# Four more raw weight buffers in the attention's memory, and fourteen unread products around its first turns, in a two-layer decoder step on eight cores

## The chip, the cores and the metric

The kernel runs on 8 cores of one Trainium2 chip. The time is the device time of the slowest core in microseconds. Each core has TensorE (PE), VectorE (DVE), ScalarE (ACT), GpSimd (POOL) and SyncE (SP), and 16 DMA engines that move data between HBM and the core's own memory. Cores 0 to 3 are one die, 4 to 7 the other. The cores share no data: each one computes 64 of the 512 positions of the prompt (even cores with two sample requests beside them) and reads all weights.

## The reference

Two layers over a prompt of 512 positions and 8 sample requests of 4 positions, with d = 1024:

```python
# layer 0
h = rms_norm(x, g); a_in, q, k, v, fg = split(h @ w_in)          # q, k normed per head, 8 heads of 64
a_out = silu(layer_norm(causal_conv31(glu(a_in))))
att   = softmax(q k^T * scale + f_q - f_k, causal) v             # samples: over 256 cached rows too
x = x + concat(a_out, att) @ w_out
x = x + relu(rms_norm(x, g) @ w_up)**2 @ w_down                  # hidden 4096
# layer 1
u, v = split(gelu(rms_norm(x, g) @ w_in_c)); v = layer_norm(v)
x = x + (u * (tril(w_s) v + b_s)) @ w_out_c
x = x + relu(rms_norm(x, g) @ w_up)**2 @ w_down
```

## The kernel before, in words

Each engine has its program written out by hand, with semaphores between them. A core holds a tile of 128 rows for its own positions; for layer 0's keys and values it also works on all 512 positions (4 tiles).

**The stream of weights.** All weights lie in HBM as 180 blocks of 128 x 1024 floats in the order of use, and SP loads them two at a time, a pair of 1 MB (`weights(p)`, L338). Pairs 0 to 3 are the convolution's branch, 4 and 5 the keys, 6 and 7 the queries, 8 and 9 the values, 10 to 13 the output projection, 14 to 29 the first MLP's way up, 30 to 45 its way down, 46 to 57 the gating layer, 58 to 89 the second MLP. The raw pairs go round 7 buffers in turn (`w_raw`, `PAIR_SLOTS`): SP waits for pair p-7 to be used before it issues pair p, and it issues in order. `w_in` counts the landings, and `w_used` the blocks that PE is done with.

**The split.** Most weights are used as two rounded parts. ACT copies a raw pair to `w_hi` (L834, five buffers from block 32 on), DVE subtracts it and leaves the rest, `w_lo`, in the raw buffer's own place (L1096). PE then makes three products for each 512 columns (`three`, L454 to L456): hi by hi, hi by lo, lo by hi. The output projections' first halves are used as they are (`native`, L706). ACT and DVE run in program order, and the splits stand at fixed places in it (`hi_upto(b)` and `lo_upto(b)`: all splits up to block b, now), some eight blocks ahead of their use.

**Between two stages** (`norm_x`) PE's product is added to x by DVE (L1364), turned by PE (`turn_x`, L724), rounded to `x_hi` by ACT (L1004), and `x_lo` is made by DVE (L1373). ACT makes `x_hi` only after a `hi_upto` that reaches up to twelve blocks on, and DVE makes `x_lo` only after its own `lo_upto`; PE needs both for the next products with x. In an MLP, ACT makes each group of 512 hidden columns (L1025, L1029), PE turns it (`turn_a`, L750).

**The attention.** PE makes the scores of 8 heads one after the other (L569 to L572, three banks), DVE finds each row's maximum (L1280), ACT the exponentials with their sums (L947), DVE scales them (L1285). PE turns a head's probabilities (`turn_p(n)`, L587), ACT copies the turned ones (`copy_p`, L955), PE multiplies by v (`values(p)`, L602). The first turn also waits for the sixth head's exponentials, and turn n >= 2 waits for the copy of turn n-2. After the first values PE turns the gathered pages of cached keys (`turn_page`, L615): it waits once for `pages_in`, that is for all eight gathers, four of keys (kc) and four of values (vc), 256 KB each, which POOL issues (L398) once the blocks of v's weights are used. While PE waits at the very start of the kernel, it makes products of a matrix of ones that nobody reads (`keep_warm(n)`, L436 to L439; FILL is 7).

**Memory.** The raw buffers are taken first. Behind them, regions are used again from stage to stage: the hidden activations a_hi and a_lo of the MLPs lie where x, h and the probabilities of the attention lay, x_hi, v1, u1, gated and others over the attention's smaller tiles.

## Time and profile before

| what | value |
|---|---|
| time, median of 3 runs | 393.31 us (392.11 to 393.42) |
| the profiled execution: its time | 392.97 us |
| its span, slowest core (5) | 391.1 us |
| spans of the cores | 381.2 to 391.1 us |
| PE busy on core 5 | 365.9 us, 94% |
| DVE, ACT, POOL busy | 76%, 65%, 6% |
| DMA moved | 103.91 MB, mean 266 GB/s |
| idle of ACT ahead of the splits L834, put down to DMA | 29.7 us |

The time of an execution is its slowest core's span and some 2 us around it. Ends of matmuls are modelled, so PE counts as busy where it is pipelined; what PE loses is seen in the idle time before its instructions. An fp32 product of the turns, of the pages and of the products of ones shows as two records.

### The profile page before, as it was taken

How to read it: one execution, taken by the hardware profiler on the slowest of the kernel's cores; microseconds unless marked ns; L12 is line 12 of the kernel's file. 1: busy time of each engine (PE TensorE's matmuls, PEld its weight loads, DVE VectorE, ACT ScalarE, POOL GpSimd, SP SyncE). 2: the span in 40 equal slices, each digit the busy share in tenths (PEclk: the TensorE clock that was granted, in tenths of full speed). 3: DMA queues.
4: the chain of work that ended last, by engine and by line, in shares of the span. 5: the costliest groups of instructions: out<-in, count | busy, mean ns of one | idle time of the engine just before them, and what ended most of it. 6: DMA issues, size and time to landing. Idle time of an engine off the chain costs nothing.

```text
span 391.1 us, 4726 instructions; the slowest of 8 cores (381.2 to 391.1 us)
## 1 busy us (share of the span) xinstructions
PE 365.9 (94%) x1748; PEld 284.2 (73%) x1748; DVE 296.1 (76%) x407; ACT 253.4 (65%) x304; POOL 24.7 (6%) x38
## 2 busy tenths in 40 slices
PE   7789999999869999999999989887998999999996
PEld 7687786678656557788878867665676788888885
DVE  1677999997583557987879849758579888888772
ACT  2654633273345847988896675678696998885660
POOL 6003400001710000000000000000000000000000
PEclk9999999999959999999999999999999999999999
DMA  8999986702980149999999999999799999999960
GB/s 196 277 335 334 322 97 203 257 27 109 260 248 3 54 162 321 309 321 348 333 338 350 337 344 333 304 347 339 254 308 310 274 321 325 344 345 334 341 236 27
DMA packets 16278, 103.91 MB, mean 266 GB/s; under 512 B 2240, under 2 KB 2504, under 8 KB 4736
## 3 DMA queue, kind: packets, MB, share of 16 engines
q1 hardware_dynamic: 14544, 98.65, 77.5%
q0 software_dynamic: 1552, 4.41, 4.4%
q10 hardware_dynamic: 160, 0.56, 0.5%
q8 instruction: 14, 0.23, 0.2%
q14 instruction: 8, 0.07, 0.1%
HBM read 102.34 MB, written 1.27 MB: 265 GB/s over the span
## 4 chain that ended last, share of the span: by engine, by line
PE 56%; DVE 14%; DMA 14%; ACT 8%; issue 4%; SPq 3%; another core or an unknown queue 1%; ACTq 0%; DVEq 0%
PE ps L454 14%; PE ps L456 14%; PE ps L455 14%; DMA w_raw<-in_w 14%; DVE w_lo L1096 4%; ACT w_hi L834 4%; PE ps L706 4%; DVE conv L1179 3%; PE ps L750 2%; DVE x_lo L1373 1%; PE ps L602 1%; ACT x_hi L1004 1%; PE ps L569 1%; PE ps L587 1%
## 5 line engine op out<-in xcount | busy, mean ns | idle before, releaser
L1096 DVE TENSOR_TENSOR w_lo<-w_raw,w_hi 128x2048 fp32r<-128x2048 f32 x78 | 177.0, 2289 | 32.5 <-ACT w_hi L834 32.2
L834 ACT ACTIVATE w_hi<-w_raw 128x2048 fp32r<-128x2048 f32 x78 | 148.2, 1914 | 35.5 <-DMA w_raw<-in_w 29.7
L454 PE MATMUL ps<-w_hi,x_hi 128*128 128x512 f32 x160 | 65.1, 407 | 6.8 <-DVE x_lo L1373 4.2
L456 PE MATMUL ps<-w_hi,x_lo 128*128 128x512 f32 x160 | 63.3, 396 | 0.0
L455 PE MATMUL ps<-w_lo,x_hi 128*128 128x512 f32 x160 | 63.2, 395 | 0.0
L454 PE MATMUL ps<-w_hi,a_hi 128*128 128x512 f32 x128 | 51.1, 399 | 1.9 <-DVE w_lo L1096 1.9
L456 PE MATMUL ps<-w_hi,a_lo 128*128 128x512 f32 x128 | 50.7, 396 | 0.0
L455 PE MATMUL ps<-w_lo,a_hi 128*128 128x512 f32 x128 | 50.6, 395 | 0.0
L454 PEld LDWEIGHTS ps<-w_hi,x_hi 128*128 128x128 f32 x160 | 30.1, 188 | 15.7 <-DVE w_lo L1096 5.4
L456 PEld LDWEIGHTS ps<-w_hi,x_lo 128*128 128x128 f32 x160 | 30.1, 188 | 7.1
L455 PEld LDWEIGHTS ps<-w_lo,x_hi 128*128 128x128 f32 x160 | 30.1, 188 | 6.2
L1179 DVE SCALAR_TENSOR_TENSOR conv<-glu,vec,conv 128x128 f32<-128x128 f32 x120 | 33.2, 346 | 0.0
L454 PEld LDWEIGHTS ps<-w_hi,a_hi 128*128 128x128 f32 x128 | 24.1, 188 | 7.9 <-DVE w_lo L1096 2.4
L456 PEld LDWEIGHTS ps<-w_hi,a_lo 128*128 128x128 f32 x128 | 24.0, 188 | 5.8
L455 PEld LDWEIGHTS ps<-w_lo,a_hi 128*128 128x128 f32 x128 | 24.1, 188 | 5.6
L454 PE MATMUL ps<-w_hi,h_hi 128*128 128x512 f32 x64 | 25.5, 398 | 0.0
L456 PE MATMUL ps<-w_hi,h_lo 128*128 128x512 f32 x64 | 25.3, 396 | 0.0
L455 PE MATMUL ps<-w_lo,h_hi 128*128 128x512 f32 x64 | 25.3, 395 | 0.0
L447 PE MATMUL ps<-xg,w_raw 128*128 128x158 f32 x128 | 18.6, 300 | 3.9 <-DMA w_raw<-in_w 3.2
L447 PEld LDWEIGHTS ps<-xg,w_raw 128*128 128x128 f32 x128 | 17.4, 189 | 4.6 <-DMA w_raw<-in_w 3.6
L1373 DVE SCALAR_TENSOR_TENSOR x_lo<-ps,vec,x_hi 128x128 fp32r<-128x128 f32 x24 | 6.8, 344 | 11.4 <-ACT x_hi L1004 11.4
L706 PE MATMUL ps<-w_raw,merged 128*128 128x512 f32 x32 | 14.6, 599 | 0.0
(225 smaller groups left out, 449.4 us busy)
## 6 DMA issues: line engine op xcount, KB each, us to landing
w_raw<-in_w SPq DMA_DIRECT2D x89, 1024.0 KB, 9.3
xT<-in_x SPq DMA_DIRECT2D x4, 512.0 KB, 9.4
cst<-in_cst SPq DMA_DIRECT2D x1, 1376.5 KB, 25.1
w_raw<-in_w SPq DMA_DIRECT2D x2, 512.0 KB, 6.8
ws<-in_ws POOLq DMA_DIRECT2D x1, 512.0 KB, 6.5
sgu_g<-in_sgu_g POOLq DMA_DIRECT2D x1, 512.0 KB, 7.6
sgu_b<-in_sgu_b POOLq DMA_DIRECT2D x1, 512.0 KB, 8.3
x<-in_xt ACTq DMA_DIRECT2D x1, 512.0 KB, 3.4
```

Source lines behind the costliest of these rows:

```text
L447: mm = pe.matmul(out, w[:, k, :], xg[:, k, :], start=(k == 0), stop=(k == KT - 1))
L454: pe.matmul(out, hi, to_hi, start=first, stop=False)
L455: pe.matmul(out, hi, to_lo, start=False, stop=False)
L456: return pe.matmul(out, lo, to_hi, start=False, stop=last)
L569: pe.matmul(out, q[:, n, :], k[:, n // 2, :], start=(q is qz_hi and k is kn_hi), stop=False, skip_group_check=True)
L587: mm = pe.transpose(ps[:, 6 + n % 2, P * t:P * t + P], prob[:, n, P * t:P * t + P], ident)
L706: mm = pe.matmul(ps[:, banks[group], :], merged[:, k, :], raw(b)[:, G * kk:G * kk + G], start=(k == 0), stop=False)
L750: mm = pe.transpose(ps[:, BANK_A[g % 2], P * t:P * t + P], a_tok[:, g % 2, P * t:P * t + P], ident)
L834: act.activation(w_hi[hi_slot[m]][:, :, :], w_raw[:, n // 2 % PAIR_SLOTS], ACT.Copy).then_inc(hi_done, 2)
L1096: dve.tensor_tensor(w_lo[:, n // 2 % PAIR_SLOTS], w_raw[:, n // 2 % PAIR_SLOTS], w_hi[hi_slot[m]][:, :, :].bitcast(F32), ALU.subtract).the ...
L1179: it = dve.scalar_tensor_tensor(out=dst, in0=src, scalar=tap, in1=dst, op0=ALU.mult, op1=ALU.add)
L1373: dve.scalar_tensor_tensor(out=x_lo[:, k, :], in0=ps[:, banks[j], P * (k % 4):P * (k % 4) + P], scalar=column(gain + k), in1=x_hi[:, k, :] ...
```

## The change

Four buffers of a pair each join the 7 raw ones, in memory that is free for a while: one (`AFTER_V`) over the second half of the rounded h once the values' weights are used, one (`AFTER_SCORES`) over what the scores have read, one (`AFTER_SAMPLES`) over the gathered pages once the samples' values are made, one (`AFTER_VALUES`) over v once all values are made and the outputs k, the forget values and v are stored. They are first taken by pairs 17, 18, 21 and 22 (`JOINS`). Two serve once, `AFTER_VALUES` is not loaded again from pair 38 on, `AFTER_SCORES` stays to the end. To free this memory the probabilities are cut into two tiles of four heads, the tile junk moves over relu and a_tok, y over merged, and the store of v gets a semaphore of its own, for which SP and POOL wait. `keep_warm` writes the last quarter of its bank instead of the first, and is called with 7 ahead of the first turn of probabilities and again behind the second.

```diff
@@ -67,10 +67,13 @@
 
 FROM_X = [(g, half * GB // 2 + n) for half in range(2) for g in range(2) for n in range(GB // 2)]
 FIRST_DONE = FROM_X.index((0, GB - 1)) + 1
+LAST_IN_VALUES = B_SV // 2 - 8
 FIRST_MORE = B_UP0 + 4
 NATIVE = (range(B_Q, B_V), range(B_OUT, B_OUT + GB), range(B_SO, B_SO + GB))
 SPLIT_PAIRS = [b for b in range(B_SPLIT, BLOCKS, 2) if not any(b in native for native in NATIVE)]
 PAIR_SLOTS = 7
+AFTER_SCORES, AFTER_V, AFTER_SAMPLES, AFTER_VALUES = range(PAIR_SLOTS, PAIR_SLOTS + 4)
+JOINS = {17: AFTER_V, 18: AFTER_SCORES, 21: AFTER_SAMPLES, 22: AFTER_VALUES}
 HI_SLOTS = 4
 AHEAD = 8
 WARM, FILL = 29, 7
...
@@ -129,8 +132,8 @@
 
 
         ring = where[0]
-        w_raw = sb("w_raw", [P, PAIR_SLOTS, 2, BW])
-        w_lo = sb("w_lo", [P, PAIR_SLOTS, 2, BW], F32R, at=ring)
+        homes = [ring + 8 * BW * s for s in range(PAIR_SLOTS)]
+        where[0] += 8 * BW * PAIR_SLOTS
         w_hi = [sb(f"w_hi{s}", [P, 2, BW], F32R) for s in range(HI_SLOTS)]
         vec = sb("vec", [P, V_N])
         cst = sb("cst", [P, K_N])
...
@@ -161,13 +164,14 @@
         vc = sb("vc", [P, REQ, PAGES, H * HD], at=zone_a + 4 * REQ * PAGES * H * HD)
         zone_b = where[0]
         h_hi = sb("h_hi", [P, KT, S], F32R)
-        prob = sb("prob", [P, H, S], at=zone_b)
+        prob_last = sb("prob_last", [P, H // 2, S], at=zone_b)
         zone_c = where[0]
         kn_hi = sb("kn_hi", [P, PAIRS, S], F32R)
         kn_lo = sb("kn_lo", [P, PAIRS, S], F32R)
         zone_e = where[0]
         k_sq = sb("k_sq", [P, 2, H * HD])
         k_tok = sb("k_tok", [P, QT, H * HD])
+        prob_first = sb("prob_first", [P, H // 2, S], at=zone_e)
         kcT = sb("kcT", [P, REQ, PAIRS, NEWC], at=zone_e)
         pT_odd = sb("pT_odd", [P, 2, S], at=zone_e + 4 * REQ * PAIRS * NEWC)
         assert zone_e + 4 * REQ * PAIRS * NEWC + 4 * 2 * S <= where[0]
...
@@ -224,18 +228,28 @@
         assert zone_c <= where[0] - 3 * 4 * D and where[0] <= zone_e
         x_hi = sb("x_hi", [P, KT, P], F32R)
         x_lo = sb("x_lo", [P, KT, P], F32R)
+        zone_r = where[0]
         relu = sb("relu", [P, 2, G])
         a_tok = sb("a_tok", [P, 2, G])
+        home_values = where[0]
+        assert home_values == zone_v
         v1 = sb("v1", [P, D])
         u1 = sb("u1", [P, D])
-        junk = sb("junk", [P, D])
+        home_scores = where[0]
+        where[0] += 8 * BW
+        assert home_scores == zone_v + 4 * QT * H * HD
+        junk = sb("junk", [P, D], at=zone_r)
+        gated = sb("gated", [P, D])
         bs = sb("bs", [P, H])
-        gated = sb("gated", [P, D])
-        y = sb("y", [P, D])
+        y = sb("y", [P, D], at=zone_x)
 
         assert where[0] <= zone_end
         w_hi.append(sb("w_hi4", [P, 2, BW], F32R))
 
+        homes += [home_scores, zone_b + 8 * BW, zone_a + 8 * BW, home_values]
+        w_raw = [sb(f"w_raw{s}", [P, 2, BW], at=at) for s, at in enumerate(homes)]
+        w_lo = [sb(f"w_lo{s}", [P, 2, BW], F32R, at=at) for s, at in enumerate(homes)]
+
         ps = ctx.enter_context(nc.psum_tensor("ps", [P, 8, 512], F32))
         ident = cst[:, AT["id"]]
 
...
@@ -283,16 +297,29 @@
         ws_ok, mix_done, g_done, g_turned, gh_done = (sem("ws_ok"), sem("mix_done"), sem("g_done"), sem("g_turned"),
                                                       sem("gh_done"))
         stored, mix_stored, chunk_stored = sem("stored"), sem("mix_stored"), sem("chunk_stored")
-        MIX_STORES = 2 + REQ
+        MIX_STORES = 1 + REQ
         KEY_STORES = 2
 
+        slot, earlier, loads = [], [], []
+        queue = [(None, s) for s in range(PAIR_SLOTS)]
+        for p in range(BLOCKS // 2):
+            if p in JOINS:
+                queue.insert(0, (None, JOINS[p]))
+            before, s = queue.pop(0)
+            earlier.append(before)
+            loads.append(slot.count(s) + 1)
+            slot.append(s)
+            once = s == AFTER_V or s == AFTER_SAMPLES
+            if not once and not (s == AFTER_VALUES and p >= LAST_IN_VALUES):
+                queue.append((p, s))
+
         def raw(b):
-            return w_raw[:, b // 2 % PAIR_SLOTS, b % 2, :]
+            return w_raw[slot[b // 2]][:, b % 2, :]
 
         def raw_in(b):
             if b == 0:
                 return w_first, 16
-            return w_in[b // 2 % PAIR_SLOTS], 16 * (b // 2 // PAIR_SLOTS + 1)
+            return w_in[slot[b // 2]], 16 * loads[b // 2]
 
         def order_of(b):
 
...
@@ -337,17 +367,28 @@
         def _(sp):
             def weights(p):
 
-                if p >= PAIR_SLOTS:
-                    b = 2 * (p - PAIR_SLOTS) + 1
+                s = slot[p]
+                if earlier[p] is None:
+                    if s == AFTER_SCORES:
+                        sp.wait_ge(s_done, H)
+                    elif s == AFTER_V:
+                        sp.wait_ge(w_used, used(B_V + GB - 1))
+                    elif s == AFTER_SAMPLES:
+                        sp.wait_ge(spv_done, 1)
+                    elif s == AFTER_VALUES:
+                        sp.wait_ge(pv_done, PAIRS)
+                        sp.wait_ge(kv_stored, 16 * KEY_STORES)
+                        sp.wait_ge(v_stored, 16)
+                else:
+                    b = 2 * earlier[p] + 1
                     if b < B_SPLIT:
                         sp.wait_ge(tile_done, b + 1)
                     else:
                         sp.wait_ge(w_used, used(b))
-                sp.dma_start(w_raw[:, p % PAIR_SLOTS], i["w"][p].rearrange("p (b c) -> p b c", b=2))\
-                  .then_inc(w_in[p % PAIR_SLOTS], 16)
+                sp.dma_start(w_raw[s][:, :, :], i["w"][p].rearrange("p (b c) -> p b c", b=2)).then_inc(w_in[s], 16)
 
             def first_block(b, done):
-                sp.dma_start(w_raw[:, 0, b], i["w"][0][:, BW * b:BW * b + BW]).then_inc(done, 16)
+                sp.dma_start(w_raw[0][:, b, :], i["w"][0][:, BW * b:BW * b + BW]).then_inc(done, 16)
 
             def x_tiles(g):
                 sp.dma_start(xT[:, 2 * g:2 * g + 2, :], i["x"][:, 2 * g:2 * g + 2, :]).then_inc(x_in[g], 16)
...
@@ -415,7 +456,7 @@
                 for n in range(REQ * PAGES):
                     gather(buf[:, n // PAGES, n % PAGES, :], i[name], n, pages_in)
             pool.wait_ge(v_ok, QT)
-            store(o["v"], v_nat[:, QT - 1, :])
+            store(o["v"], v_nat[:, QT - 1, :], v_stored)
 
             pool.wait_ge(s_done, H)
             pool.dma_start(ws[:, :, :], i["ws"]).then_inc(sgu_in, 16)
...
@@ -436,7 +478,7 @@
             def keep_warm(n):
 
                 for _ in range(n):
-                    pe.matmul(ps[:, 3, 0:P], ones[:, :], ones[:, :], start=True, stop=True)
+                    pe.matmul(ps[:, 3, 384:S], ones[:, :], ones[:, :], start=True, stop=True, skip_group_check=True)
 
             def features(b, out):
 
...
@@ -670,8 +712,10 @@
                     mm = pe.matmul(ps[:, bank, 0:P], ones[:, :], src[:, c, :], start=(c == 0), stop=(c == CT - 1))
                 mm.then_inc(done, 1)
 
+            keep_warm(FILL)
             turn_p(0)
             turn_p(1)
+            keep_warm(FILL)
             for p in range(PAIRS):
                 if p < PAIRS - 1:
                     turn_p(2 * p + 2)
```

Left out are the places where `w_raw[:, b // 2 % PAIR_SLOTS]` becomes `w_raw[slot[b // 2]]` and `prob[:, n, :]` becomes `prob(n)`.

SP's loads of weight pairs, from pair 1 on, before (the number behind w_raw is the tile's; one tile holds all 7 buffers; `x79` are pairs 11 to 89):

```order
L346 DMA w_raw_49<-in_w 128x2048 x4
L367 DMA cst_56<-in_cst 128x2753
L346 DMA w_raw_49<-in_w 128x2048 x2
L346 DMA w_raw_49<-in_w 128x2048 [waits tile_done] x4
L346 DMA w_raw_49<-in_w 128x2048 [waits w_used] x79
```

The same queue now, from pair 14 on (w_raw0 to w_raw6 are the old buffers, w_raw7 `AFTER_SCORES`, w_raw8 `AFTER_V`, w_raw9 `AFTER_SAMPLES`, w_raw10 `AFTER_VALUES`):

```order
L388 DMA w_raw0_133<-in_w 128x2048 [waits w_used]
L388 DMA w_raw1_134<-in_w 128x2048 [waits w_used]
L388 DMA w_raw2_135<-in_w 128x2048 [waits w_used]
L388 DMA w_raw8_141<-in_w 128x2048 [waits w_used]
L388 DMA w_raw7_140<-in_w 128x2048 [waits s_done]
L388 DMA w_raw3_136<-in_w 128x2048 [waits w_used]
L388 DMA w_raw4_137<-in_w 128x2048 [waits w_used]
L388 DMA w_raw9_142<-in_w 128x2048 [waits spv_done]
L388 DMA w_raw10_143<-in_w 128x2048 [waits v_stored,kv_stored,pv_done]
L388 DMA w_raw5_138<-in_w 128x2048 [waits w_used]
L388 DMA w_raw6_139<-in_w 128x2048 [waits w_used]
L388 DMA w_raw0_133<-in_w 128x2048 [waits w_used]
```

The fourth and fifth of these rows are pairs 17 and 18, which now wait for the values' weights and for the scores; pair 19 stands behind them with the wait that pair 17 had; the eighth and ninth are pairs 21 and 22.

PE from the end of the last head's scores to the third turn of probabilities, before (ps is the accumulator, cst holds the mask and the identity, the waits are for semaphores):

```order
L569 MATMUL ps<-kn_lo,qz_hi 128x512
L569 MATMUL ps<-kn_hi,qz_lo 128x512
L571 MATMUL ps<-f_k,f_q 128x512
L572 MATMUL ps<-cst 128x128
L587 MATMUL ps<-cst,prob 128x128 [waits exp_done,p_ok]
L587 MATMUL ps<-cst,prob 128x128 x3
L587 MATMUL ps<-cst,prob 128x128 [waits smp_ok,p_ok]
L587 MATMUL ps<-cst,prob 128x128 x3
L587 MATMUL ps<-cst,prob 128x128 [waits p_copied,p_ok]
L587 MATMUL ps<-cst,prob 128x128 x3
```

And now:

```order
L611 MATMUL ps<-kn_hi,qz_lo 128x512
L613 MATMUL ps<-f_k,f_q 128x512
L614 MATMUL ps<-cst 128x128
L481 MATMUL ps<-ones 128x128 x7
L629 MATMUL ps<-cst,prob_first 128x128 [waits exp_done,p_ok]
L629 MATMUL ps<-cst,prob_first 128x128 x3
L629 MATMUL ps<-cst,prob_first 128x128 [waits smp_ok,p_ok]
L629 MATMUL ps<-cst,prob_first 128x128 x3
L481 MATMUL ps<-ones 128x128 x7
L629 MATMUL ps<-cst,prob_first 128x128 [waits p_copied,p_ok]
L629 MATMUL ps<-cst,prob_first 128x128 x3
```

The seven products of ones stand once ahead of the wait for the sixth head's exponentials, and once between the second and the third turn; nothing else moved.

## Rows read from the trace of the kernel before

**Rows 1.** The cores: span and mean granted clock of PE.

```profile
core 0: 387.3 us, clock 0.987
...
core 5: 391.1 us, clock 0.987
```

**Rows 2.** Core 5, busy us of each engine, PE clock and DMA by stretch.

```profile
120.00:130.00 10.00, 10.00 (x93) 6.69 (x90) 2.45 (x11) 5.45 (x12) 0.00 (x0) 1.00 0.01 2
...
240.00:260.00 20.00, 17.78 (x79) 14.08 (x78) 15.03 (x12) 11.51 (x15) 0.00 (x0) 1.00 1.00 321
...
340.00:360.00 20.00, 20.00 (x92) 16.18 (x91) 16.14 (x11) 15.50 (x12) 0.00 (x0) 1.00 0.99 335
```

**Rows 3.** The SP queue's own waits: us in total, times, longest.

```profile
SPq L346 <- PE ps L706: 53.6, 4, 42.4
```

**Rows 4.** The chain that ended last, from 219 us: start, us, what.

```profile
221.98 9.34 DMA w_raw<-in_w
```

**Rows 5.** Core 5, PE's timeline: start, us, what [idle before <-releaser].

```profile
201.70 0.66 PE L750 MATMUL ps<-cst,a_tok 128*128 128x128 f32 x4 [0.69 <-ACT a_tok L1029]
...
232.94 0.40 PE L455 MATMUL ps<-w_lo,a_hi 128*128 128x512 f32 x1
...
233.17 0.40 PE L456 MATMUL ps<-w_hi,a_lo 128*128 128x512 f32 x1
...
235.50 0.50 PE L454 MATMUL ps<-w_hi,a_hi 128*128 128x512 f32 x1 [1.94 <-DVE w_lo L1096]
...
255.21 0.47 PE L454 MATMUL ps<-w_hi,x_hi 128*128 128x512 f32 x1 [2.22 <-DVE x_lo L1373]
```

**Rows 6.** Core 5, ACT and DVE ahead of PE's row at 235.50.

```profile
229.14 1.92 ACT L834 ACTIVATE w_hi<-w_raw 128x2048 fp32r<-128x2048 f32 x1 [1.13 <-DMA w_raw<-in_w]
...
232.12 1.13 DVE L1373 SCALAR_TENSOR_TENSOR x_lo<-ps,vec,x_hi 128x128 fp32r<-128x128 f32 x4 [5.05 <-ACT x_hi L1004]
```

**Rows 7.** Core 0, PE's waits from 180 to 260 us.

```profile
PE ps L454 <- DVE w_lo L1096: 2.0, 1, 2.0
...
PE ps L454 <- DVE x_lo L1373: 1.8, 1, 1.8
```

**Rows 8.** Core 5, what DMA moved from 160 to 260 us.

```profile
DMA packets 4592, 33.47 MB, mean 335 GB/s; under 512 B 510, under 2 KB 510, under 8 KB 510
```

**Rows 9.** Core 0, busy time and granted clock from 250 to 255 us.

```profile
250.00:255.00 5.00, 5.00 (x16) 3.92 (x17) 2.75 (x4) 0.98 (x3) 0.00 (x0) 0.66 1.01 338
```

**Rows 10.** Core 5, PE's first products, the seven of 128 columns.

```profile
10.87 1.72 PE L439 MATMUL ps<-ones 128*128 128x128 f32 x14
```

**Rows 11.** Core 5, DVE and PE in the attention.

```profile
108.18 0.69 DVE L1280 TENSOR_REDUCE soft<-ps 128x1 f32<-128x512 f32 x1 [3.57 <-remote]
...
109.83 1.94 PE L587 MATMUL ps<-cst,prob 128*128 128x128 f32 x8 [3.86 <-ACT prob L947]
...
112.69 1.94 PE L587 MATMUL ps<-cst,prob 128*128 128x128 f32 x8 [0.93 <-ACT pT_even L955]
...
116.47 3.21 PE L615 MATMUL ps<-cst,kc 128*128 128x128 f32 x16
```

**Rows 12.** Core 0, PE in the attention.

```profile
109.49 1.12 PE L587 MATMUL ps<-cst,prob 128*128 128x128 f32 x8 [1.96 <-ACT pT_even L955]
...
112.33 1.97 PE L615 MATMUL ps<-cst,kc 128*128 128x128 f32 x8
```

**Rows 13.** The gathers: core 5's last issue; core 0's landings and who waited.

```profile
105.02 0.95 POOL L398 DMA_INDIRECT vc<-in_cache_v,idx  x1 [0.27 <-issue]
...
DMA to landing us min/median/max: 4.5/5.3/6.0
...
  PEld ps L615: 0.5, 1
```

**Rows 14.** Core 5, what DMA moved from 97 to 101 us, and its queue.

```profile
DMA packets 122, 0.87 MB, mean 217 GB/s; under 512 B 16, under 2 KB 16, under 8 KB 16
...
q1 hardware_dynamic: 122, 0.87, 79.6%
```

More of the change, by code:

```diff
@@ L243, in ident_of @@
             return cst[0:n, AT["id"].start:AT["id"].start + n]
-        w_first, w_in = sem("w_first"), [sem(f"w_in{s}") for s in range(PAIR_SLOTS)]
+        w_first, w_in = sem("w_first"), [sem(f"w_in{s}") for s in range(len(homes))]
         hi_done, lo_done, w_used = sem("hi_done"), sem("lo_done"), sem("w_used")
@@ L263, in build @@
         k_turned, k_hi, k_lo = sem("k_turned"), sem("k_hi"), sem("k_lo")
-        kv_stored = sem("kv_stored")
+        kv_stored, v_stored = sem("kv_stored"), sem("v_stored")
         v_ok = sem("v_ok")
@@ L302, in block_at, with prob @@
             return SPLIT_PAIRS[n]
+        def prob(n):
+            return (prob_first, prob_last)[n // (H // 2)][:, n % (H // 2), :]
         hi_slot, hi_taken = [], []
@@ L321, in lo_of @@
         def lo_of(b):
-            return w_lo[:, b // 2 % PAIR_SLOTS, b % 2, :]
+            return w_lo[slot[b // 2]][:, b % 2, :]
         def used(b):
@@ L425, in _ @@
             pool.wait_ge(kv_stored, 16 * KEY_STORES)
+            pool.wait_ge(v_stored, 16)
             pool.wait_ge(w_used, used(B_UP0 - 1))
@@ L586, in turn_p @@
                 for t in range(QT):
-                    mm = pe.transpose(ps[:, 6 + n % 2, P * t:P * t + P], prob[:, n, P * t:P * t + P], ident)
+                    mm = pe.transpose(ps[:, 6 + n % 2, P * t:P * t + P], prob(n)[:, P * t:P * t + P], ident)
                 mm.then_inc(p_turned, 1)
@@ L833, in hi_upto @@
                             act.wait_ge(w_used, used(block_at(hi_taken[m]) + 1))
-                        act.activation(w_hi[hi_slot[m]][:, :, :], w_raw[:, n // 2 % PAIR_SLOTS], ACT.Copy).then_inc(hi_done, 2)
+                        act.activation(w_hi[hi_slot[m]][:, :, :], w_raw[slot[n // 2]][:, :, :], ACT.Copy).then_inc(hi_done, 2)
                     split[0] += 2
@@ L946, in _ @@
                 act.wait_ge(max_done, n + 1)
-                act.activation(prob[:, n, :], ps[:, 4 + n % 3, :], ACT.Exp, bias=soft[:, 0, n:n + 1],
+                act.activation(prob(n), ps[:, 4 + n % 3, :], ACT.Exp, bias=soft[:, 0, n:n + 1],
                                accum_out=soft[:, 1, n:n + 1]).then_inc(exp_done, 1)
@@ L1091, in lo_upto @@
                             dve.wait_ge(hi_done, split_made(n + e))
-                            dve.tensor_tensor(w_lo[:, n // 2 % PAIR_SLOTS, e], raw(n + e), hi_of(n + e).bitcast(F32),
+                            dve.tensor_tensor(lo_of(n + e), raw(n + e), hi_of(n + e).bitcast(F32),
                                               ALU.subtract).then_inc(lo_done, 1)
@@ L1095, in lo_upto @@
                         dve.wait_ge(hi_done, split_made(n))
-                        dve.tensor_tensor(w_lo[:, n // 2 % PAIR_SLOTS], w_raw[:, n // 2 % PAIR_SLOTS],
+                        dve.tensor_tensor(w_lo[slot[n // 2]][:, :, :], w_raw[slot[n // 2]][:, :, :],
                                           w_hi[hi_slot[m]][:, :, :].bitcast(F32), ALU.subtract).then_inc(lo_done, 2)
@@ L1284, in softmax_scale @@
                 seq.link(dve.reciprocal(soft[:, 2, n:n + 1], soft[:, 1, n:n + 1]))
[L1285 removed]
+                dve.tensor_scalar(prob(n), prob(n), soft[:, 2, n:n + 1], None, ALU.mult).then_inc(p_ok, 1)
             def sample_prep():
```

1 line of the change is left out of this document (removed).

## The prediction

> **What bounds the kernel now.** I read the cores first [rows 1]: core 5 is the slowest with 391.1 us, core 0 is the slowest of the other die with 387.3 us. Then the busy time by stretch [rows 2]: in the attention the DMA engines stand still (0.01 of 120 to 130 us, 2 GB/s), from 240 to 260 us they are full (1.00) while PE is busy for 17.78 of 20 us, and from 340 to 360 us both are full. So there are three regimes: PE, ACT and DVE in turn in the attention, DMA and PE in the first MLP and the gating layer, PE alone at the end. The waits of the SP queue tell why DMA stands still: one load of a weight pair waited 42.4 us for the first products of the output projection [rows 3], since a pair's load waits until the pair seven before it is used.
>
> The chain that ended last has DMA links in the middle of the kernel, one of 9.34 us from 221.98 us on [rows 4]. PE itself sits idle at three places before 260 us [rows 5]: 0.69 us before the turn of the last hidden group (201.70 us), 1.94 us at 235.50 us for w_lo, 2.22 us at 255.21 us for x_lo. What stands behind them is one pattern: ACT in program order must split weight pairs that have not landed (1.13 us of waiting for DMA ahead of the split at 229.14 us) before it may make x_hi, and DVE then waits 5.05 us for x_hi and only after x_lo makes the next w_lo [rows 6]. Core 0 shows 2.0 and 1.8 us at the same places [rows 7].
>
> **The four buffers.** They remove nothing and add no bytes: the loads of pairs 17, 18, 21 and 22 no longer wait for pair p-7. Pair 17 goes out when the values' weights are used, 18 when the last scores are made. SP is in order, so 19 still waits for the pair that 17 waited for; 20 follows, and then 21 and 22 at once, since their waits have long ended. Two buffers are used once, one until pair 38's turn, one stays: pair p waits for p-11 first, for p-9 from 31 on, for p-8 after 48.
>
> A pair is 1.049 MB; at the 335 GB/s of the stretch from 160 to 260 us [rows 8] that is 3.13 us. PE needs 12 products at 0.23 us between starts (232.94 to 233.17, rows 5), 2.8 us a pair, and a turn (0.66 us in the row at 201.70) at each second pair while it makes the hidden layer. So in the first MLP DMA is the slower one, and before and after the change alike pairs land in the full stretch 3.13 us apart. The change moves all these landings ahead by a lead: at least the 2 pairs moved while DMA stood still, 6.3 us, at most 4 pairs, 12.5 us. What PE could gain is its three stalls. Counted from the last start plus 0.23 us to the next start the middle one is 235.50-233.40 = 2.10 us, 0.16 us more than its idle column (the modelled end of a product lies later than the next one may start); with the same 0.16 us the others are 0.85 and 2.38 us. The sum is 5.3 us on core 5. The lead is larger even at its lower bound, and a buffer's round of nine pairs, 9 x 2.8 = 25.2 us, holds the 9.34 us of a DMA link [rows 4], ACT's split (1.92 us, rows 6) and DVE's behind it. Would the next link hold PE at the same place? At 235.50 it would not: x_hi could start when its turn is made, some 3 us ahead of now. At 255.21 DVE has two more w_lo between x and x_lo, so up to 0.5 us may stay, a guess. I take 5.3 us, with 3.5 us as the lower bound (idle column less that rest and the first stall), 5.6 as the upper. After 260 us PE waits for chains of x, relu and the gates, not for a landing, and the last stage is PE alone, so a later lead is worth nothing. On core 0 the two stalls make 3.8 us and twice 0.16, 4.1 us. Besides, its granted clock is 0.66 from 250 to 255 us [rows 9], right behind its stall: 0.34 of full speed short over 5 us is 1.7 us of PE's time, of which I take 1.5. So 5.6 us, with 4.1 as the lower bound.
>
> **The seven products, twice.** Fourteen records, seven products, took 1.72 us near the start [rows 10]. On core 5 PE is idle 3.86 us ahead of the first turns, because DVE could read the sixth head's scores only at 108.18 us, 3.57 us after it was ready for them [rows 11]. The first seven lie in that idle time. During it the granted clock fell to 1.2 GHz: eight records of a turn take 1.94 us there, and 1.12 us on core 0 at 2.4 GHz [rows 11, 12]. If the clock stays up, turns 0 and 1 end at 110.9 us and the second seven at 112.6 us, about when ACT's copy lets turn 2 start now (112.69). So the second costs nothing either, and turns 2 and 3 give back 1.94-1.12 = 0.8 us, the first values behind them, slow in the same way, I take as 0.9 us, the pages (3.21 us now) as 0.6 us: 2.3 us. If the clock still falls in the 2.2 us of idle time that are left, the second seven cost up to 1.9 us: bounds -2.3 and +1.9. On core 0 PE waits 1.96 us between turn 1 and turn 2 at full clock; 2 x 1.72 us go into 1.96 us, so turn 2 comes 1.5 us later.
>
> **What the early loads take.** PE may turn the first page of keys only when all eight gathers have landed. On core 0 it already waits 0.5 us for the last gather, so they end at 112.3 us [rows 12, 13]; on core 5 the last one is issued at 105.02 us, and with core 0's 5.3 us lands at 110.3 us, 6.2 us ahead of the pages at 116.47 [rows 11, 13]. Pair 17 is now in front of them, and pair 18 among them. From 97 to 101 us DMA moved 0.87 MB, 217 GB/s, and all of it on queue 1, which carries the weights [rows 14]; at 335 GB/s 0.47 MB more would fit. So pair 17 delays the gathers by (1.05-0.47)/0.335 = 1.7 us (0 to 3.1), pair 18 by 3.1 us (0 to 3.1), since a weight row is 8 KB and a gathered row 2 KB and both sit in the same engines. I take 4.8 us, bounds 0 and 6.2.
> The Trainium skill (DMA: Bandwidth & Descriptors, Queues, rings and completion order) says that each DMA engine takes turns between its queues, a packet at a time, so the gathers would move beside pair 17. The rows neither bear it out nor refute it: from 97 to 101 us only queue 1 moved though a gather had been issued. By that rule the delay is nearer to 1 us, which is the second rival.
>
> **The sum.** Core 0: 387.3 - 5.6 + 4.8 = 386.5 us; the 1.5 us of the products lie inside the 4.8, since turn 2 and the pages wait behind each other. Core 5: the pages could start at 114.7 us, the gathers land at 115.1: 391.1 - 5.3 - 1.4 - 0.6 = 383.8 us. So the other die's core 0 ends last, 386.5 us. The profiled execution took 392.97 us for a span of 391.1, 1.9 us around it: 388.4 us. The median of the runs shown, 393.31, is 0.3 us above that execution, within their spread. I say 388.4.
> The wait added on SP for the last scores has only pairs 18 and later behind it, and they were not issued before 138 us anyway. The moved store of v has its own semaphore; the gathers ahead of it are as before. The other moved buffers (y, junk, the probabilities in halves) add no instruction and no wait.
>
> **Rivals.** (1) The forecast: stalls gone, gathers late, 386.5 to 390 us. 0.50.
> (2) The stalls go and the gathers aren't late, by the rule above or because their 5 us is their own latency. Core 0 then pays 1.5 us: 387.3-5.6+1.5 = 383.2, core 5 391.1-5.3-2.3 = 383.5 us; 385.4 us. For it: DMA had free slots before the first gather moved. Against: the wait of 0.5 us for the last gather on core 0. 0.22.
> (3) The stalls are not the loads' but the order on ACT and DVE: x_hi stands behind splits whatever lands. Then only attention terms are left: core 0 387.3+4.8 = 392.1, 394.0 us, or with little delay 391.5. Against: ACT's wait before these splits is named DMA. 0.08.
> (4) Slower. On core 5 the 3.57 us that DVE waited for scores that PE had made fall in the stretch of the gathers, and POOL waited for the same signal. If that hold lasts as long as the gathers are moving, it grows by their delay, 4.8 to 6.2 us; then core 5 has 391.1-5.3+6.2 = 392.0 and, with the second seven at the low clock, 393.9 us; 395.8 us. It decides once the hold grows by more than 5.3+2.3 = 7.6 us, or 5.3 with the clock low. For it: the hold is there only while DMA is full; against: from 200 to 260 us DMA is full and nothing is held. 0.20, half of it still faster.
>
> Faster by over 0.5% (what a measurement can tell from no change; under 391.3 us) is (1), (2) and half of (4): 0.82. Within 0.5%: half of (3), a quarter of (4): 0.10. Slower: the rest, 0.08. The range goes from (2) to the upper part of (4), 385 to 392 us.
>
> **What would show it.** Landed pairs 17 and 18 before 115 us; no DMA wait ahead of ACT's splits from 190 to 260 us, and no idle PE over 0.5 us at the three places; PE's first page later on core 0 by about 5 us, with the gathers named as what ended the wait; the last stage as long as before. It is wrong if the stalls stay, if the hold on DVE grows past 7 us, or if the slowest core is again 5 with its low clock.

## The result: 0.4% faster, and the slowest core has changed dies

The changed kernel took 390.90 us in the median of 7 runs (390.04 to 392.33), the kernel before 393.31 us on the same chip (391.78 to 394.06). The ratio is 0.9956, with a 95% interval from 0.9936 to 0.9976. So it is faster: by 2.4 us (0.6%) by the medians and by 0.4% by the ratio, whose interval has the 0.5% in it that I had set as what can be told from no change. The forecast was 4.9 us. Some executions of every kernel, on the chips of the experiments above all, had some cores at a lower granted clock for a long stretch; the ratios with an interval leave these out, the medians don't.

The cores of the changed kernel, with the median of each die, beside [rows 1]; the profiled execution took 390.9 us.

```profile
core 0: 385.6 us, clock 0.991
core 1: 389.1 us, clock 0.987
core 2: 388.2 us, clock 0.987
...
core 5: 383.9 us, clock 0.996
...
die 0 (median of its cores): 387.1 us, clock 0.989
die 1 (median of its cores): 384.0 us, clock 0.998
```

Before, these medians were

```profile
die 0 (median of its cores): 384.1 us, clock 0.997
die 1 (median of its cores): 390.2 us, clock 0.989
```

Cores 4 to 7 gained 6.2 us and cores 0 to 3 lost 3.0, so the slowest core of the profiled execution is no longer 5 but 1. In the seven executions a core of 0 to 3 ended last four times, cores 2 and 4 together twice, and core 7 once. The rest of this section says where, by the starts of four kinds of work: the first scores, the first output projection, x's first sum, and x's first sum in the gating layer, called the gating layer's x below. "Attention" is the time from the first of these to the second. Differences are after minus before, in us:

| | first scores at | attention | x's first sum to the gating layer's x | span |
|---|---|---|---|---|
| core 0 | 96.9, 94.7 | 34.3, 40.8: +6.5 | 142.4, 136.5: -5.9 | -1.7 |
| core 1 | 94.3, 97.1 | 32.7, 41.8: +9.1 | 140.4, 136.6: -3.8 | +7.9 |
| core 2 | 96.0, 95.7 | 32.7, 42.1: +9.4 | 140.7, 136.6: -4.1 | +4.7 |
| core 5 | 95.9, 96.8 | 39.2, 36.8: -2.4 | 142.2, 136.6: -5.6 | -7.2 |

The last stage, from the gating layer's x to the end of the last sum, is unchanged at 100.6 us. The first scores start at 94.3 to 97.0 us before and at 94.6 to 98.0 us after, anywhere in that range on any core, so the change isn't behind these differences.

**The stalls are gone.** Core 5 by stretches of 20 us, columns as in [rows 2]. From 200 to 260 us PE is busy for 59.2 us, before for 19.31 + 18.07 + 17.78 = 55.2 us. Before, the first two stretches, then all three after the change:

```profile
200.00:220.00 20.00, 19.31 (x86) 15.34 (x85) 17.50 (x11) 13.93 (x11) 0.00 (x0) 1.00 1.00 342
220.00:240.00 20.00, 18.07 (x80) 14.32 (x79) 13.85 (x12) 14.93 (x13) 0.00 (x0) 1.00 0.99 344
```

```profile
200.00:220.00 20.00, 20.00 (x88) 16.13 (x87) 15.54 (x9) 15.86 (x10) 0.00 (x0) 1.00 1.00 340
220.00:240.00 20.00, 20.00 (x89) 16.17 (x88) 17.88 (x13) 14.92 (x14) 0.00 (x0) 1.00 1.00 345
240.00:260.00 20.00, 19.20 (x85) 15.21 (x84) 14.13 (x15) 14.47 (x21) 0.00 (x0) 1.00 1.00 331
```

What ended ACT's waits on core 5 from 180 to 260 us names the cause. Before:

```profile
ACT w_hi L834 <- DMA w_raw<-in_w: 15.9, 13, 2.2
```

and after the change, where no DMA is named and ACT waits for PE to have used a block:

```profile
ACT w_hi L878 <- PE ps L498: 8.9, 11, 0.9
```

**Cores 0 to 3 wait for the gathers.** PE on core 1: the seven products twice, turns 0 and 1, turns 2 and 3, the values, then the pages of keys, 6.20 us of idle time in front of them, where before core 0 had 0.5 us [rows 13] and core 1 none. (A row of eight turned probabilities is two turns of four products, and the sixteen of the pages are four pages: a transpose shows as one record and not as two, as was said above. Only the products of ones and of the values show two.)

Before, where the pages follow the values at once:

```profile
107.96 1.09 PE L602 MATMUL ps<-pT_even,v_nat 128*64 128x128 f32 x16
108.98 1.09 PE L615 MATMUL ps<-cst,kc 128*128 128x128 f32 x8
```

And after:

```profile
106.68 1.73 PE L481 MATMUL ps<-ones 128*128 128x128 f32 x14
108.25 1.04 PE L629 MATMUL ps<-cst,prob_first 128*128 128x128 f32 x8
109.12 1.73 PE L481 MATMUL ps<-ones 128*128 128x128 f32 x14
110.68 1.04 PE L629 MATMUL ps<-cst,prob_first 128*128 128x128 f32 x8
111.65 1.09 PE L644 MATMUL ps<-pT_even,v_nat 128*64 128x128 f32 x16
118.94 3.83 PE L657 MATMUL ps<-cst,kc 128*128 128x128 f32 x16 [6.20 <-DMA vc<-in_cache_v,idx]
```

The four gathers of values on core 1, from issue to landing, before and after:

```profile
DMA to landing us min/median/max: 4.8/5.0/5.2
```

```profile
DMA to landing us min/median/max: 8.8/10.2/12.8
```

The slowest one takes 12.8 - 5.2 = 7.6 us longer. On core 0 it takes 11.0 instead of 6.0, on core 2 12.3 instead of 5.6. The wait costs more than itself: during it the granted clock falls, and the four pages, sixteen products, then take 3.83 us. Core 1 by 5 us:

```profile
110.00:115.00 5.00, 2.75 (x32) 2.33 (x30) 5.00 (x21) 1.09 (x3) 0.00 (x0) 1.00 1.02 300
115.00:120.00 5.00, 1.06 (x5) 1.06 (x6) 1.24 (x5) 0.00 (x0) 0.00 (x0) 0.70 1.01 310
120.00:125.00 5.00, 5.00 (x37) 4.44 (x35) 0.00 (x0) 3.73 (x7) 0.00 (x0) 0.62 0.43 166
```

Core 1's +9.1 us are +1.0 from the first scores to turn 2 (the products), +6.2 from there to the first page (gathers) and +1.8 from there to the samples' scores (clock).

**Cores 4 to 7 wait little for them.** Ahead of their first page cores 4 to 7 sit idle for 1.82, 0, 1.73 and 0.49 us, cores 0 to 3 for 4.80, 6.20, 6.02 and 5.27. Core 4, whose clock stayed up:

```profile
117.12 1.09 PE L657 MATMUL ps<-cst,kc 128*128 128x128 f32 x8 [1.82 <-DMA vc<-in_cache_v,idx]
```

Core 5, the rows that answer to [rows 11]:

```profile
107.38 1.73 PE L481 MATMUL ps<-ones 128*128 128x128 f32 x14
110.66 1.07 PE L629 MATMUL ps<-cst,prob_first 128*128 128x128 f32 x8 [1.55 <-ACT prob_last L991]
111.56 1.73 PE L481 MATMUL ps<-ones 128*128 128x128 f32 x14
113.53 1.12 PE L629 MATMUL ps<-cst,prob_first 128*128 128x128 f32 x8 [0.24 <-ACT pT_even L999]
...
115.60 1.10 PE L657 MATMUL ps<-cst,kc 128*128 128x128 f32 x8
```

The turns take 1.07 and 1.12 us instead of 1.94: the clock stayed up. The hold on DVE is still there (2.79 us of idle time ahead of the sixth head's maximum, 3.57 before). I read it as a hold of the signal that the scores are made, since the SP queue and POOL see it as well; SP waits for that signal before it issues pair 18. Its waits from 100 to 115 us, on core 1 and on core 5:

```profile
SPq L388 <- PE ps L614: 8.8, 1, 8.8
```

```profile
SPq L388 <- remote: 11.3, 1, 11.3
```

So pair 18 goes out 12.3 us after the first scores on core 5 and 9.8 us after them on core 1. The rows show a second reason why this die waits less: its PE comes to the pages later. Counted from the first scores PE is ready for them at 15.7 us on cores 0 to 3 and at 17.3 to 18.8 us on cores 4 to 7, where the hold stands ahead of or between their turns. The pages then start at 20.5 to 21.9 us on cores 0 to 3 and at 19.1, 18.8, 19.2 and 19.3 us on cores 4 to 7. So the gathers were late on the die with the hold too, 1.2 to 2.8 us less than on the other where PE waited for them. Their landings on this die are not in the trace.

### The profile page after: what moved, and what is told of

Its sections match the earlier page's. It is cut to its first block, busy times and chain, and to the rows that moved or that the text cites. A ratio compares the mean times of both kernels' runs of the same rounds, so it can differ in the third digit from the quotient of the medians.

```text
span 389.1 us, 4784 instructions; the slowest of 8 cores (383.6 to 389.1 us)
## 1 busy us (share of the span) xinstructions
PE 368.9 (95%) x1776; PEld 289.4 (74%) x1776; DVE 293.9 (76%) x407; ACT 252.6 (65%) x304; POOL 25.8 (7%) x38
## 4 chain that ended last, share of the span: by engine, by line
PE 63%; DVE 12%; DMA 10%; ACT 5%; issue 4%; SPq 3%; POOL 2%; ACTq 0%; DVEq 0%
PE ps L496 17%; PE ps L498 17%; PE ps L497 17%; DMA w_raw<-in_w 7%; DVE w_lo L1140 4%; PE ps L750 4%; DMA vc<-in_cache_v,idx 3%; DVE conv L1223 3%; ACT w_hi L878 2%; PE ps L794 2%; DVE x_lo L1417 1%; POOL kc L439 1%; PE ps L657 1%; SPq L394 1%; POOL vc L439 1%
## 5 line engine op out<-in xcount | busy, mean ns | idle before, releaser
L878 ACT ACTIVATE w_hi<-w_raw 128x2048 fp32r<-128x2048 f32 x78 | 146.4, 1911 | 17.7 <-DMA w_raw<-in_w 9.0
L1223 DVE SCALAR_TENSOR_TENSOR conv<-glu,vec,conv 128x128 f32<-128x128 f32 x120 | 33.2, 344 | 0.0
L489 PE MATMUL ps<-xg,w_raw 128*128 128x158 f32 x128 | 20.3, 318 | 1.8 <-DVE xg L1149 1.6
L489 PEld LDWEIGHTS ps<-xg,w_raw 128*128 128x128 f32 x128 | 19.1, 204 | 2.5 <-DVE xg L1149 2.0
L481 PE MATMUL ps<-ones 128*128 128x128 f32 x100 | 14.5, 313 | 2.2 <-POOL ones L422 2.2
L481 PEld LDWEIGHTS ps<-ones 128*128 128x128 f32 x100 | 14.1, 228 | 2.2 <-POOL ones L422 2.2
```

Source lines behind the costliest of these rows:

```text
L481: pe.matmul(ps[:, 3, 384:S], ones[:, :], ones[:, :], start=True, stop=True, skip_group_check=True)
L489: mm = pe.matmul(out, w[:, k, :], xg[:, k, :], start=(k == 0), stop=(k == KT - 1))
L878: act.activation(w_hi[hi_slot[m]][:, :, :], w_raw[slot[n // 2]][:, :, :], ACT.Copy).then_inc(hi_done, 2)
L1223: it = dve.scalar_tensor_tensor(out=dst, in0=src, scalar=tap, in1=dst, op0=ALU.mult, op1=ALU.add)
```

## The experiments

Theory A: pairs 17 and 18 beside the gathers take back, on the die without the hold, what the landings give. Theory B: it is the fourteen products that cost the rest.

The experiments ran on three chips (1 to 4, 5 to 8 and 9 to 12 on one each), with runs of the kernel before on each. There the granted clock of pairs of cores also fell to about 0.8 for long stretches of dense work behind the attention; it fell in every one of these kernels at some time, so their whole times scatter by 1% and more. I therefore read the attention in the profile first and the whole time second. The whole times that the expectations name for numbers 1 to 4 were reckoned from the chip of the result, where the kernel before took 393.31 us; on the first of these three it took 398.19, and none of the four came into theory A's range (number 1 fell into theory B's). What decides between the theories is the attention.

**1. The products alone**, put into the kernel before:

```diff
+            keep_warm(FILL)
             turn_p(0)
             turn_p(1)
+            keep_warm(FILL)
```

> The kernel before with nothing but the two calls of seven unread products (and their place in the bank). Theory A (the early pairs stand in front of the gathers and take back the gain; the products are nearly free): PE's turns 2 and 3 come 1.5 us later on cores 0 to 3, while cores 4 to 7, which end last, keep the full clock in the attention and gain 2 us: 391 to 392.5 us. Theory B (the products take the gain back, 2 x 1.72 us on PE): 394.5 to 397 us, all cores later.

Measured: 396.51 us (394.01 to 399.23), the kernel before 398.19 (396.83 to 405.87). Attention 33.6 to 33.7 us on cores 0 to 3, 35.4, 36.9, 35.2 and 36.9 on cores 4 to 7.

**2. The buffers alone**, the changed kernel without the products:

```diff
-            keep_warm(FILL)
             turn_p(0)
             turn_p(1)
-            keep_warm(FILL)
```

> The changed kernel without the fourteen products. Theory A: the first page on cores 0 to 3 still waits for the gathers, 8 us behind the first values, and all cores' clock is low again in the attention: 389.5 to 392.5 us. Theory B: 386 to 388 us.

Measured: 396.66 us (394.97 to 398.54). Attention 40.4 to 41.2 us on cores 0 to 3; 39.6, 39.4, 36.8 and 38.5 on cores 4 to 7. The wait is there without one product; core 2's PE:

```profile
109.64 1.09 PE L644 MATMUL ps<-pT_even,v_nat 128*64 128x128 f32 x16
117.32 3.83 PE L657 MATMUL ps<-cst,kc 128*128 128x128 f32 x16 [6.59 <-DMA vc<-in_cache_v,idx]
```

From x's first sum at the end of the first MLP to the gating layer's x it takes 61.3 us on all cores, with the products alone 63.4 to 66.4. The wait without a product speaks against B.

**3. Pairs 17 and 18 behind the gathers** (18 follows 17 on the queue):

```diff
                     elif s == AFTER_V:
                         sp.wait_ge(w_used, used(B_V + GB - 1))
+                        sp.wait_ge(pages_in, 16 * 2 * REQ * PAGES)
```

> The changed kernel, but SP waits for all eight gathers before it issues pair 17, so pairs 17 and 18 come behind them. Theory A: the gathers land as before the change, the first page isn't waited for, DMA stands still long enough afterwards for both pairs, and the 3.8 to 5.5 us between x's first sum and the gating stage stay: 386 to 388 us, die 4 to 7 the slower one again. Theory B: 390 to 391.5 us, as the change. A third, that the lead needs pair 17 early: the idle times of PE at the three places come back in part, 389 to 391 us.

Measured: 395.01 us (393.0 to 396.21). Attention 33.6 to 33.7 us on cores 0 to 3; from the first MLP's x to the gating layer's 61.3 us, as in the changed kernel. Both gains at once, which is A's case. Core 2, its gathers of values and its pages:

```profile
DMA to landing us min/median/max: 5.2/5.5/5.9
```

```profile
111.45 1.09 PE L645 MATMUL ps<-pT_even,v_nat 128*64 128x128 f32 x16
112.48 1.09 PE L658 MATMUL ps<-cst,kc 128*128 128x128 f32 x8
```

**4. Only pair 18 behind them**: the same wait in the branch for AFTER_SCORES.

```diff
                     if s == AFTER_SCORES:
                         sp.wait_ge(s_done, H)
+                        sp.wait_ge(pages_in, 16 * 2 * REQ * PAGES)
```

> The changed kernel, but only pair 18 waits for the gathers; pair 17 goes out early. Theory A, with its prices for the two pairs apart (about 3 us each at 335 GB/s): on cores 0 to 3 the gathers land 3 to 4 us after the time of the kernel before and some 4 us ahead of the changed one: 387.5 to 389.5 us. If it is pair 17 alone that blocks them, 390 to 391; if pair 18 alone, 386 to 388. Theory B: 390 to 391.5 us.

Measured: 393.46 us (393.39 to 393.59). Attention 39.1 (its clock fell), 35.4, 35.7 and 35.1 us on cores 0 to 3. Core 2:

```profile
DMA to landing us min/median/max: 8.3/8.9/9.7
```

```profile
115.55 1.09 PE L658 MATMUL ps<-cst,kc 128*128 128x128 f32 x8 [2.02 <-DMA vc<-in_cache_v,idx]
```

This prices each pair. The longest of the four landings, as the median over cores 0 to 3: 5.75 us before, 9.1 with pair 17 alone, 12.25 in the changed kernel. Pair 17 costs the gathers 3.4 us, and pair 18 behind it 3.1. The first and the last of these are from the chip of the result; on the chip of number 4 it was 5.55 us in number 1 and 12.1 in number 2, so 3.55 and 3.0. By the whole time number 4 is ahead of number 3, although its attention is longer: at this scatter the whole times can't rank the two.

**5 and 6. The changed kernel and number 3 again, side by side.**

> The changed kernel as it is, beside the kernel before and the next three kernels on one chip. Theory A (pairs 17 and 18 ahead of the gathers take back most of what the landings give) expects again an attention of 40.5 to 42 us on cores 0 to 3 (32.7 to 34.3 before) and a stretch from x's first sum to the gating layer's x of 136.5 us wherever the clock stays up (140.4 to 142.4 before), so 0.5 to 3 us less than the kernel before. Theory B (the fourteen products cost the rest) expects an attention of at most 35.5 us on cores 0 to 3, and no wait for gathers there.

> The kernel with pairs 17 and 18 behind the gathers once more, now beside the changed kernel on the same chip. Theory A: the attention of cores 0 to 3 is 33.6 us against 40.5 to 42 in the changed kernel, the stretch behind it the same 136.5 us at full clock in both; cores 4 to 7 stay at 35.3 to 36.9. Since the slowest core is of cores 0 to 3 in the changed kernel and could then be any core, 3 to 5 us less than the changed kernel. Theory B: within 1 us of the changed kernel.

Measured: 394.06 us (392.37 to 399.0) and 391.67 us (387.82 to 398.27), the kernel before 397.54 (395.42 to 398.43, 11 runs). The changed kernel is 3.5 us under the kernel before by the medians, but all 11 executions of the latter had cores 0 to 3 at a granted clock of 0.95 to 0.98, so this is no price of the change. Number 3's order is worth 2.4 us more by the medians and 4.5 by the fastest runs (3 to 5 expected). The place of the hold was a miss: on this chip it sits on cores 0 to 3, and the roles of the dies are swapped. In the changed kernel cores 4 to 7 now wait for gathers (3.34 to 6.36 us, attention 38.5 to 42.2 us) and cores 1 to 3 do not (35.3 to 36.9). Core 0 is of the die with the hold and waited 3.35 us all the same, its clock fell, and its attention took 39.9 us: the hold doesn't always spare a core. With pairs 17 and 18 behind them the attention is 33.6 to 33.7 and 35.2 to 36.9. SP's wait followed it: 8.8 us on core 5, and on core 1 of the changed kernel

```profile
SPq L388 <- remote: 11.4, 1, 11.4
```

**7. Pairs 15 and 16 behind the gathers too.**

```diff
+                if p == 15:
+                    sp.wait_ge(pages_in, 16 * 2 * REQ * PAGES)
```

> The changed kernel with the wait for the gathered pages ahead of pair 15, so that pairs 15 to 18 all go out behind the gathers. If the 5 us of a gather from issue to landing and the hold of 3 to 3.6 us on DVE (maximum of the sixth head, cores 4 to 7) come from the weights that move beside the gathers: gathers land in 3 to 4 us, the hold falls under 1.5 us, and the attention is 33 us on cores 0 to 3 and 33 to 34 on cores 4 to 7, against 33.6 and 35.3 to 36.8 with pairs 17 and 18 alone behind them. If they are the gathers' own: 5 us and 3 us as before, the attention 33.6 and 35.3 to 36.9. The stretch behind the attention is 136.5 us at full clock either way, since four pairs still fit between the gathers and the output projection.

Measured: 391.79 us (387.42 to 392.86). The landings became shorter, the hold did not. Core 5's gathers of values and core 1's maximum:

```profile
DMA to landing us min/median/max: 3.9/4.4/4.5
```

```profile
108.98 0.69 DVE L1326 TENSOR_REDUCE soft<-ps 128x1 f32<-128x512 f32 x1 [2.82 <-PE ps L616]
```

Part of the gathers' 5 us is the weights beside them (number 6 has 5.7 us at most on core 5), but no PE waits for it. The hold has the same length with weights moving beside the gathers or not. In the result, too, core 5's DVE took the sixth head's maximum 4.7 us after PE had made its scores, where it had been 4.8 us, though the gathers took longer. So rival 4's mechanism, that it lasts as long as the gathers move, falls. Attention 35.3 to 36.9 and 33.6 to 33.7 us, as in number 6.

**8. A lead of two pairs**, number 3 with

```diff
-JOINS = {17: AFTER_V, 18: AFTER_SCORES, 21: AFTER_SAMPLES, 22: AFTER_VALUES}
+JOINS = {17: AFTER_V, 18: AFTER_SCORES}
```

> The kernel with pairs 17 and 18 behind the gathers, and the two buffers for pairs 21 and 22 left out: a lead of two pairs, 6.3 us, in place of four. The forecast's sum held that two pairs are already more than the three stalls of 5.3 us: then the stretch from x's first sum to the gating layer's x is 136.5 to 137.5 us at full clock, as with four. If the stalls need the longer lead (landings late by more than the idle time of PE shows, since DMA is the slower one from 200 to 260 us), it is 138 to 140 us.

Measured: 392.98 us (389.56 to 396.64). On cores 4 and 5, whose clock stayed up, the stretch took 136.8 and 136.9 us, against 136.5 with four pairs. The lead of two does nearly all of it.

**9 to 12. The products, each set alone, none and both**, all with pairs 17 and 18 behind the gathers. Number 9 has the upper line, 11 the lower, 10 neither, 12 both:

```diff
+            keep_warm(FILL)
             turn_p(0)
             turn_p(1)
+            keep_warm(FILL)
```

> Pairs 17 and 18 behind the gathers, and of the products only the seven ahead of the first turn. If the first seven keep the clock up on the die whose DVE is held and the second seven only fill time, then the held die keeps its attention of 35.3 to 36.9 us and the other die comes down from 33.6 to 32.7 us, as in the kernel before. If it is the second seven that keep the clock up (idle time ahead of turn 2), the clock falls there and the held die goes up to 36.5 to 38.5 us.

> Pairs 17 and 18 behind the gathers, and no products: the four buffers alone, without what their loads took from the gathers. The held die pays what the clock costs, 37 to 39 us of attention as in the kernel before, the other die is at 32.7 us in place of 33.6. Against the same kernel with both products 1 to 2 us more where the held die is the slowest, within 1 us where it isn't. The theory that the products are a cost everywhere expects less time than with them.

> Pairs 17 and 18 behind the gathers, and only the seven products behind the second turn. If the clock falls in the idle time ahead of the first turn (3.86 us on core 5 of the kernel before), these seven run at the low clock on the held die: attention 38 to 40 us there, 33.6 on the other die. If it falls only behind the turns: 35.3 to 36.9 us, as with both.

> The same with both sets of products once more, as the measure for the three above on this chip: attention 33.6 us on the die that isn't held and 35.3 to 36.9 on the held one, 136.5 us from x's first sum to the gating layer's x at full clock, 4 to 6 us less than the kernel before.

Measured, times in us; the kernel before took 394.69 (391.98 to 402.57, 11 runs):

| | median, fastest | attention, cores 0 to 3 | attention, cores 4, 5, 6, 7 (held) |
|---|---|---|---|
| none | 395.45, 393.14 | 32.7 to 34.3 | 38.5, 39.0, 36.8, 38.2 |
| first seven | 396.65, 386.68 | 32.7 to 33.7 | 35.4, 39.2, 36.7, 38.1 |
| second seven | 392.12, 385.99 | 32.7 to 33.2 | 36.9, 38.0, 35.3, 38.0 |
| both | 394.36, 385.87 | 33.6 | 35.4, 36.9, 35.2, 36.8 |

The ratio to the kernel before is 0.984 (0.978 to 0.989) with the first, 0.983 (0.977 to 0.989) with the second and 0.999 (0.994 to 1.005) with none. With both there is no such ratio, as a single execution, 385.87 us, ran without a lower clock; number 12's expectation of 4 to 6 us less than the kernel before came to 0.3 us by the medians and 6.1 by the fastest. The kernel with none has cores at a lower clock in the last stage (111.3 us of it on cores 0 and 1 against 100.6), so its 0.999 is no price for the products; the attention is. Core 0 without products:

```profile
320.00:340.00 20.00, 20.00 (x87) 16.71 (x85) 14.95 (x9) 14.14 (x14) 0.00 (x0) 0.81 1.00 299
```

Core 5's turns from 0 and from 2 on, with the first seven alone (the clock falls ahead of turn 2), the second alone (it falls ahead of turn 0, and the products pay), and both:

```profile
109.34 1.06 PE L630 MATMUL ps<-cst,prob_first 128*128 128x128 f32 x8 [1.53 <-ACT prob_last L991]
112.21 1.94 PE L630 MATMUL ps<-cst,prob_first 128*128 128x128 f32 x8 [1.80 <-ACT pT_even L999]
```

```profile
109.50 1.55 PE L630 MATMUL ps<-cst,prob_first 128*128 128x128 f32 x8 [2.39 <-ACT prob_last L991]
110.84 2.91 PE L482 MATMUL ps<-ones 128*128 128x128 f32 x14
113.59 1.04 PE L630 MATMUL ps<-cst,prob_first 128*128 128x128 f32 x8
```

```profile
109.27 1.07 PE L630 MATMUL ps<-cst,prob_first 128*128 128x128 f32 x8 [1.54 <-ACT prob_last L992]
110.17 1.73 PE L482 MATMUL ps<-ones 128*128 128x128 f32 x14
112.14 1.12 PE L630 MATMUL ps<-cst,prob_first 128*128 128x128 f32 x8 [0.24 <-ACT pT_even L1000]
```

Both together are worth 1.4 to 3.1 us on the held die. On the other they cost 0.9 and 0.7 us on cores 1 and 2 (33.6 us against 32.7 and 32.9) and give back 0.6 and 0.7 on cores 0 and 3, whose clock fell without them. My expectation for the first seven alone, that they suffice or do nothing, was too simple: core 4 kept the good value, and cores 5, 6 and 7 had the one without products. The second seven alone came out between the two outcomes that I had written down (38 to 40, or 35.3 to 36.9 us), at 35.3 to 38.0: on core 5 they run at the low clock themselves, but turn 2 behind them is at full clock again.

## Why the forecast was wrong

In short: the term for the early loads, 4.8 us, was too small. The gathers landed 5.0 us later on core 0 and 6.3 to 7.6 us on cores 1 to 3, and the low clock behind the wait, 1.5 to 2.4 us, had been put at nothing. So cores 0 to 3 lost 6.5 to 9.4 us in the attention.

**Right: the stalls.** The three places had 5.3 us on core 5 and 5.6 on core 0; the stretch lost 5.6 and 5.9 us. ACT's waits for DMA vanished with them, so they hung on landings, and rival 3 falls. The sum took a lead of two pairs as enough; number 8 shows that within 0.4 us. (Two slips that decide nothing: the lower bound of 3.5 us comes to 3.7 by its own terms, and half of rival 3 with a quarter of rival 4 is 0.09, not 0.10.)

**Right: the products on core 5.** Forecast -2.3 us by themselves and -2.0 with the gathers' delay in it, the attention became 2.4 us shorter. Core 5 as a whole was forecast at 383.8 us and took 383.9; that they agree so closely is luck, as the gains were 0.3 and 0.4 us larger than forecast and the first scores started 0.9 us later than in the execution before. On the other die the products cost 1.0 us (forecast 1.5).

**Wrong: what the early loads take, in its size.** The step said 1.7 us for pair 17 and 3.1 for pair 18, 4.8 in all, 6.2 at most. Number 4 puts pair 17 at 3.4 and pair 18 at 3.1, 6.5 us together. By cores it was 5.0 us on core 0, for which the sum was made, 7.6 on core 1, 6.7 on core 2 and 6.3 on core 3. The 0.47 MB that I took off pair 17, because DMA moved only 217 GB/s from 97 to 101 us [rows 14], were no discount: the pair cost more than its whole 3.13 us. From 110 to 120 us core 1's DMA was full at 300 to 310 GB/s, and the gathers shared it to the end. What each queue moved on core 1 from 112 to 116 us, while pair 18 (q1) and the values' gathers (q0) were both under way, in packets, MB and share; the line on top sorts the packets of both by size:

```profile
DMA packets 218, 1.19 MB, mean 297 GB/s; under 512 B 29, under 2 KB 29, under 8 KB 117
q1 hardware_dynamic: 105, 0.83, 63.1%
q0 software_dynamic: 113, 0.36, 36.2%
```

The rule of the Trainium skill (DMA: Bandwidth & Descriptors, Queues, rings and completion order), that a DMA engine takes turns between its queues a packet at a time, agrees with this: 105 and 113 packets, about one for one. But the packets differ in size. Of the 218, 29 are small ones under 512 B, 88 are under 8 KB and 101 are larger, which are q1's weight rows; so q0's carry 0.36 MB in 88, some 4.1 KB each, against 8.2 KB. About equal turns left q0 0.36 MB of 1.19, 30%, and the gathers were late all the same. Not all of q0 need be gathers: the store of v and three loads of 512 KB for the gating layer were issued behind them on the same queue, as before the change. Rival 2, which read the rule as a delay of about 1 us, falls with it.

**Missing: what the wait costs after it.** PE idle for 4.8 to 6.2 us lost its clock, and from the first page to the samples' scores it took 1.5 us longer on core 0, 1.8 on core 1, 2.4 on core 2 and 2.1 on core 3. The forecast had seen this on core 5 of the kernel before [rows 11] and did not apply it to the wait that it predicted itself.

**Too simple: one core for four.** The sum for cores 0 to 3 was made on core 0 alone, the slowest of them before: 386.5 us, measured 385.6. That is luck: core 0's attention lost 6.5 us and not 4.8, and its first scores started 2.2 us earlier than in the execution before. Besides, core 0 had already paid for a late gather and a low clock (34.3 us of attention against 32.7 on the others), and the starts of its neighbours vary by 3 us. Core 1 lost 9.1 us in the attention, gained 3.8 us behind it, and began its scores 2.8 us later than in the execution before: 381.2 + 9.1 - 3.8 + 2.8 = 389.3, measured 389.1. That is 2.6 us above the forecast's span, and 390.9 against 388.4 us in time. With the forecast's own 4.8 and 4.1 us core 1 would have come to 381.9 us, so a sum for each core alone would not have found this. With the costs as measured and the starts as before, core 2 ends last, at 383.5 + 9.4 - 4.1 = 388.8 us, 2.3 us above the forecast; that much is the cost, and which core it is, the starts decide.

**Rival 4** named the wrong mechanism, as number 7 shows; the die with the hold was even spared in part, because its PE comes to the pages 1.6 to 3.2 us later and its pair 18 goes out 2.1 to 2.5 us later. How much each of the two gives is argued from starts and waits on two chips and not shown; I did not take the hold away, nor do I know what it comes from.

The kernel of number 3, the change with one wait more, keeps both gains: the short attention, and the short stretch behind it wherever the clock stayed up, stood in all three of its profiles. What that is worth in whole time is less sure. It took 0.992 of the kernel before by the medians of number 3, 0.985 by those of number 6 (391.67 to 397.54) and 0.999 by those of number 12 (394.36 to 394.69), where the clock fell in all but one execution; by the fastest of number 12 it is 0.984 (385.87 to 391.98).

## What to carry to other kernels

A prefetch that is issued early because its buffer is free still takes the DMA engines from whatever is on the path at that moment; issue it behind the small gathers that somebody waits for, if the lead allows it, as two pairs out of four were enough here. When a forecast predicts a new wait on PE, add what the clock costs behind it. And where the slowest of eight cores is forecast, do the sum for each core that the new cost touches, with a cost of its own: the same two pairs delayed the gathers by 5.0 us on one core and 7.6 on its neighbour.
